# Experts 14 and 15 added by one-hot products on TensorE, the other experts' rows gathered during expert 15, in a two-layer encoder with a mixture of experts

## The edit

The results of experts 0 to 13 go to `y_rows` as before, but ScalarE multiplies them by the gate of their slot on the way out of PSUM; the gates are put in slot order by a product on TensorE. GpSimd gathers them once expert 15's gate product is done and expert 13's rows are stored. A token whose expert is 14 or 15 reads a row of zeros. VectorE adds the two gathered rows of each tile to x with plain additions, tiles 0 and 1 ahead of the splits of experts 14's and 15's results, tiles 2 and 3 behind. Those results stay in SBUF, split in high and low parts, and are multiplied by one-hot matrices (`picks`, made once per layer after expert 0) on TensorE; the sum for each tile lies in two PSUM banks and VectorE adds it to x. Expert 15's down product goes to banks 6 and 7 instead of 4 and 5. Chunk 0 of layer 1's weights is loaded after expert 13's rows are stored, chunk 1 after the early additions, chunk 2 after chunk 0 has been used; the high part of chunk 0 lies in two ring units and is made between the copies of experts 14 and 15. VectorE mixes the additions with the splits and normalizations of the next layer. The gate arithmetic moves ahead of the splits of expert 0's up weights. Some semaphores are merged.

```diff
@@ loads
                 if layer == 0:
-                    for s in range(3):
-                        load(1, s, qkv_use(1, s, 0), cols(qkv_w[1], s), KD)
+                    sp.wait_ge(y_written, 16 * GATHERED + 16)
+                    load(1, 0, qkv_use(1, 0, 0), cols(qkv_w[1], 0), KD)
...
+                if layer == 0:
+                    sp.wait_ge(early_added, TT)
+                    load(1, 1, qkv_use(1, 1, 0), cols(qkv_w[1], 1), KD)
+                    sp.wait_ge(chunk_done[0], qkv_use(1, 0, 0))
+                    load(1, 2, qkv_use(1, 2, 0), cols(qkv_w[1], 2), KD)
@@ GpSimd
+                pool.wait_ge(slots_ready, layer + 1)
+                pool.wait_ge(unit_used, nth(GATE, NE - 1) + (UNITS * layer + 2))
+                pool.wait_ge(y_written, 16 * GATHERED * (layer + 1) + 16)
+                for t in range(TT):
+                    for a in range(2):
+                        pool.indirect_dma_start(y_got(layer, t, a), None, y_rows,
+                                                bass.IndirectOffsetOnAxis(ap=slot_of[:, a * TT + t:a * TT + t + 1], axis=0),
+                                                bounds_check=ZERO_ROW, oob_is_err=False).then_inc(y_loaded[t], 16)
...
-                pool.wait_ge(slots_ready, layer + 1)
-                pool.wait_ge(y_written, 16 * NE * (layer + 1) + 16)
-                for t in range(TT):
-                    for a in range(2):
-                        pool.indirect_dma_start(y_got_of[layer][:, t, a, :], None, y_rows,
-                                                bass.IndirectOffsetOnAxis(ap=slot_of[:, a * TT + t:a * TT + t + 1], axis=0),
-                                                bounds_check=NE * P - 1, oob_is_err=False).then_inc(y_loaded[t], 16)
@@ ScalarE
                     for n in range(2):
-                        act.activation(y_sb[:, n * CH:(n + 1) * CH], bank(2 + n), ACT.Copy).then_inc(y_copied, 1)
+                        act.activation(y_sb[:, n * CH:(n + 1) * CH], bank(2 + n), ACT.Copy,
+                                       scale=slot_gate[:, bass.ds(e, 1)]).then_inc(y_copied, 1)
...
+                def y_high(i, at):
+
+                    e = GATHERED + i
+                    act.wait_ge(unit_used, nth(DOWN, e) + (done + 2))
+                    for n in range(2):
+                        act.activation(rounded(y_part(i, 0)[:, n * CH:(n + 1) * CH]), bank(at + n), ACT.Copy,
+                                       scale=slot_gate[:, e:e + 1]).then_inc(y_copied, 1)
...
                 hidT_high(NE - 1)
-                results(NE - 2)
-                act.wait_ge(unit_used, done + UNITS)
-                act.activation(y_last[:, 0:CH], bank(4), ACT.Copy).then_inc(y_copied, 2)
-                act.wait_ge(y_copied, 2 * NE * (layer + 1))
-                act.wait_ge(y_end_copied, layer + 1)
-                act.dma_start(y_rows[(NE - 1) * P:NE * P], y_last).then_inc(y_written, 16)
+                y_high(0, 2)
+                if layer == 0:
+                    w_high(1, 0, 0)
+                    w_high(1, 0, 1)
+                y_high(1, 6)
...
-                if layer == 0:
-
-                    act.wait_ge(y_written, 16 * NE + 16)
-                    w_high(1, 0, 0)
-                    w_high(1, 0, 1)
@@ VectorE
                 unit_low(GATE, 0, 0, 1)
+                dve.wait_ge(gate_exps, 2 * (layer + 1))
...
+                for a in range(2):
+                    dve.tensor_tensor(gate_hot[a], e_hot[a], bc(gate[:, a], NE), ALU.mult).then_inc(hits_ready, 1)
                 unit_low(UP, 0, 0, 0)
+                xT_lower(0)
                 unit_low(UP, 0, 0, 1)
-                xT_lower(0)
+                full(7)
+                dve.tensor_copy(slot_gate, bank(7, NE)).then_inc(slot_gate_ready, 1)
...
                 expert(0, 0, first=True)
+                for i in range(2):
+                    dve.tensor_tensor(picks[i], iota.unsqueeze(1).to_broadcast([P, TT, P]), bc(tok_from[:, i], P),
+                                      ALU.is_equal).then_inc(hits_ready, 1)
...
-                dve.wait_ge(unit_used, done + UNITS)
-                dve.tensor_copy(y_last[:, CH:D], bank(5)).then_inc(y_end_copied, 1)
+
+                def early_add(t):
+
+                    dve.wait_ge(y_loaded[t], 32 * (layer + 1))
+                    link(dve.tensor_tensor(x[:, t, :], x[:, t, :], y_got(layer, t, 0), ALU.add))
+                    dve.tensor_tensor(x[:, t, :], x[:, t, :], y_got(layer, t, 1), ALU.add).then_inc(early_added, 1)
+
+                def y_low(i, at):
+
+                    e = GATHERED + i
+                    for n in range(2):
+                        dve.wait_ge(y_copied, 2 * e + (2 * NE * layer + n + 1))
+                        dve.scalar_tensor_tensor(rounded(y_part(i, 1)[:, n * CH:(n + 1) * CH]), bank(at + n), slot_gate[:, e:e + 1],
+                                                 read_rounded(y_part(i, 0)[:, n * CH:(n + 1) * CH]), ALU.mult, ALU.subtract
+                                                 ).then_inc(y_split, 1)
+
+                early_add(0)
+                y_low(0, 2)
+                early_add(1)
+                y_low(1, 6)
+                early_add(2)
+                early_add(3)
...
+                def last_add(t):
+
+                    dve.wait_ge(sums_full, TT * layer + t + 1)
+                    dve.wait_ge(early_added, TT * layer + t + 1)
+                    dve.tensor_tensor(x[:, t, :].rearrange("p (n c) -> p n c", n=2), psum[:, SUM_BANK[t]:SUM_BANK[t] + 2, :],
+                                      x[:, t, :].rearrange("p (n c) -> p n c", n=2), ALU.add).then_inc(x_done, 1)
+
+                last_add(0)
+                last_add(1)
                 if layer == 0:
                     w_low(1, 0, 0)
+                    norm(2, 0)
+                last_add(2)
+                if layer == 0:
+                    hT_low(1, 0)
+                    norm(2, 1)
+                last_add(3)
+                if layer == 0:
+                    hT_low(1, 1)
+                    norm(2, 2)
+                    hT_low(1, 2)
+                    norm(2, 3)
                     w_low(1, 0, 1)
-                for t in range(TT):
-                    dve.wait_ge(y_loaded[t], 32 * (layer + 1))
-                    link(dve.scalar_tensor_tensor(x[:, t, :], y_got_of[layer][:, t, 0, :], gate[:, 0, t:t + 1], x[:, t, :],
-                                                  ALU.mult, ALU.add))
-                    dve.scalar_tensor_tensor(x[:, t, :], y_got_of[layer][:, t, 1, :], gate[:, 1, t:t + 1], x[:, t, :],
-                                             ALU.mult, ALU.add).then_inc(x_done, 1)
-                    if layer == 0 and t:
-                        norm(2, t - 1)
-                    if layer == 0 and t > 1:
-                        hT_low(1, t - 2)
-                if layer == 0:
-                    norm(2, TT - 1)
-                    hT_low(1, TT - 2)
-                    hT_low(1, TT - 1)
+                    hT_low(1, 3)
@@ TensorE
+                pe.wait_ge(hits_ready, 6 * layer + 4)
+                fill(7, counted=False)
+                for a in range(2):
+                    for t in range(TT):
+                        ins = pe.matmul(bank(7, NE), hits[a][:, t, :].bitcast(F32), gate_hot[a][:, t, :],
+                                        start=a == 0 and t == 0, stop=a == 1 and t == TT - 1)
+                ins.then_inc(bank_full[7], 1)
...
-                down(NE - 1, 1, first=True, to=4)
+                down(NE - 1, 1, first=True, to=6)
...
+                def add_up(i, t):
+
+                    pe.wait_ge(y_split, 4 * layer + 2 * i + 2)
+                    for part in range(2):
+                        for n in range(2):
+                            ins = pe.matmul(bank(SUM_BANK[t] + n), picks[i][:, t, :], rounded(y_part(i, part)[:, n * CH:(n + 1) * CH]),
+                                            start=i == 0 and part == 0, stop=i == 1 and part == 1)
+                    if i == 1:
+                        ins.then_inc(sums_full, 1)
+
+                pe.wait_ge(hits_ready, 6 * layer + 6)
+                for t in range(3):
+                    add_up(0, t)
+                for t in range(3):
+                    add_up(1, t)
+                add_up(0, 3)
+                add_up(1, 3)
```

More of the change, by code:

```diff
@@ L36 @@
 EPS = 1e-6
-N_PARAM = 16
+N_PARAM = 17
 HIGHEST = 3e38
@@ L43 @@
 FAR_ROW = 1 << 20
+GATHERED = NE - 2
+ZERO_ROW = GATHERED * P
 TILE_COLS = P // ROWS
@@ L153, in further_dve @@
     return 2 * q + (ROWS_LISTED + 1 + ("xT", "hid").index(step))
+OVER_ADDED = ROWS_LISTED + 2 * NE * MORE
 def further_pe(q, step):
@@ L283, in build @@
         beyond = cut(2, TT)
+        slot_gate = cut(NE)
+        tok_last, tok_from = cut(2), cut(2, TT)
+        gate_hot = [e_logit, chosen]
         def view(name):
@@ L314, in build @@
         hits = [hits_all[:, a] for a in range(2)]
-        y_last = xg
```

(85 more changed lines are left out.)

39 lines of the change are left out of this document (21 added, 18 removed).

## The program it belongs to

```python
g_prob = jax.nn.softmax((xt @ wr_g + br_g).astype(f32), axis=-1)
g_p, g_idx = lax.top_k(g_prob, 1)                   # one of 4 groups
e_l, e_idx = lax.top_k(e_in, TOP_K_INNER)           # two of its 4 experts
gate = jax.nn.softmax(e_l, axis=-1) * g_p
expert = g_idx * EXPERTS_PER_GROUP + e_idx
...
hid = jax.nn.silu(xb @ w_gate[e]) * (xb @ w_up[e])  # 1024 -> 512
return hid @ w_down[e]                              # 512 -> 1024
...
y = jnp.zeros_like(xt).at[slot_tok].add(ys * slot_w[:, None].astype(ys.dtype))
x = x + y
```

## Where the time went without the edit

| what | value |
|---|---|
| median of 3 runs | 1274.71 us |
| the profiled execution's own time | 1277.06 us |
| its span | 1275.2 us |
| TensorE matmul busy (PE) | 1150.7 us, 90% |
| VectorE (DVE) | 836.4 us, 66% |
| ScalarE (ACT) | 739.1 us, 58% |
| GpSimd (POOL) | 235.5 us, 18% |
| share of PE in the chain that ended last | 84% |
| DVE, DMA, ACT, POOL in that chain | 5%, 3%, 3%, 1% |
| mean granted TensorE clock | 0.952 |

### Profiler output for the unedited kernel

One profiled execution on the slowest core, in us unless ns is written; L12 is line 12 of the kernel. 1 busy time (PEld: TensorE's weight loads), 2 busy tenths in 40 slices (PEclk: granted clock), 3 DMA queues, 4 the chain that ended last, 5 costly groups with the idle time before them and its releaser, 6 DMA issues.

```text
span 1275.2 us, 16829 instructions
## 1 busy us (share of the span) xinstructions
PE 1150.7 (90%) x5788; PEld 926.7 (73%) x5788; DVE 836.4 (66%) x973; ACT 739.1 (58%) x945; POOL 235.5 (18%) x244
## 2 busy tenths in 40 slices
PE   5999999897799999999399998998959999999991
PEld 4878766586678888888278885666847788888880
DVE  4333176534698888988453324887356989888883
ACT  4333276525288787787233434777254877878760
POOL 3503555001111011110410071321010111101102
PEclk9999999896799999999789999999978999999996
DMA  9633243075499999999803140100847999999946
GB/s 296 178 106 122 71 113 87 23 273 187 171 349 392 391 390 372 398 390 340 282 32 132 67 144 32 44 30 9 321 142 244 351 392 393 392 388 381 392 185 231
DMA packets 131571, 294.32 MB, mean 231 GB/s; under 512 B 14408, under 2 KB 20696, under 8 KB 131520
## 3 DMA queue, kind: packets, MB, share of 16 engines
q1 hardware_dynamic: 113552, 253.57, 55.4%
q10 hardware_dynamic: 10928, 22.73, 4.6%
q0 software_dynamic: 7040, 17.34, 4.2%
HBM read 278.37 MB, written 23.62 MB: 237 GB/s over the span
## 4 chain that ended last, share of the span: by engine, by line
PE 84%; DVE 5%; ACT 3%; issue 3%; DMA 3%; POOL 1%; SPq 0%; POOLq 0%; ACTq 0%; DVEq 0%
PE psum L1702 28%; PE psum L2022 27%; PE psum L2047 13%; PE psum L2007 2%; PE psum L1887 2%; PE psum L1823 2%; PE psum L1722 1%; PE psum L1729 1%; PE psum L1795 1%; PE psum L1903 1%; PE psum L1807 1%; PE psum L2030 1%; PE psum L1894 1%; PE psum L1676 1%; POOL ring L799 1%
## 5 line engine op out<-in xcount | busy, mean ns | idle before, releaser
L2022 PE MATMUL psum<-ring_rounded,work_rounded 128*128 128x512 f32 x512 | 201.3, 393 | 0.0
L1702 PE MATMUL psum<-work_rounded,hT_rounded 128*128 128x512 f32 x480 | 189.7, 395 | 2.7 <-DVE ring_rounded L1214 2.7
L1702 PE MATMUL psum<-work_rounded,h_rounded 128*128 128x512 f32 x448 | 175.9, 393 | 0.0
L1702 PE MATMUL psum<-ring_rounded,hT_rounded 128*128 128x512 f32 x416 | 163.4, 393 | 0.0
L2047 PE MATMUL psum<-down_hi_rounded,work_rounded 128*128 128x512 f32 x480 | 156.1, 396 | 0.0
L1465 DVE TENSOR_TENSOR ring_rounded<-ring,down_hi_rounded 128x2048 fp32r<-128x2048 f32 x60 | 134.8, 2289 | 31.1 <-ACT down_hi_rounded L1092 31.1
L1214 DVE TENSOR_TENSOR ring_rounded<-ring,work_rounded 128x2048 fp32r<-128x2048 f32 x30 | 69.0, 2302 | 124.2 <-ACT work_rounded L841 124.2
L1465 DVE TENSOR_TENSOR ring_rounded<-ring,h_rounded 128x2048 fp32r<-128x2048 f32 x64 | 143.8, 2289 | 0.7 <-ACT h_rounded L1092 0.7
L1465 DVE TENSOR_TENSOR ring_rounded<-ring,hT_rounded 128x2048 fp32r<-128x2048 f32 x64 | 143.8, 2285 | 0.0
L1092 ACT ACTIVATE h_rounded<-ring 128x2048 fp32r<-128x2048 f32 x64 | 119.1, 1917 | 4.3 <-DMA h_rows<-h 4.3
L841 ACT ACTIVATE work_rounded<-ring 128x2048 fp32r<-128x2048 f32 x30 | 57.3, 1914 | 108.7 <-PE psum L1702 103.5
(11 more groups left out here) (197 smaller groups left out, 2042.8 us busy)
## 6 DMA issues: line engine op xcount, KB each, us to landing
ring<-in_moe_w_gate SPq DMA_DIRECT2D x64, 1024.0 KB, 11.2
ring<-in_moe_w_up SPq DMA_DIRECT2D x64, 1024.0 KB, 13.3
ring<-in_moe_w_down SPq DMA_DIRECT2D x64, 1024.0 KB, 13.4
y_rows<-work ACTq DMA_DIRECT2D x32, 512.0 KB, 6.9
ring<-in_na_w_qkv SPq DMA_DIRECT2D x12, 1024.0 KB, 10.8
ring<-in_diff_w_qkv SPq DMA_DIRECT2D x12, 1024.0 KB, 7.5
ring<-in_na_w_o SPq DMA_DIRECT2D x4, 1024.0 KB, 6.2
h_rows<-h ACTq DMA_DIRECT2D x8, 512.0 KB, 5.7
```

Of the source, the lines that this page charges most:

```text
L1702: ins = pe.matmul(bank(b0 + t), rounded(l), rounded(r[:, k, :]), start=b == 0 and k == 0 and n == 0, stop=b == 1 and k == 3 and n == 2)
L2022: ins = pe.matmul(bank(to), rounded(l[:, k, :]), rounded(r), start=k == 0 and n == 0, stop=k == KD - 1 and n == 2)
```

## Timing with the edit

New time over old: 0.9896, so faster.

The changed kernel took 1261.39 us (median of 4 runs, 1259.99 to 1264.84) against 1274.41 us before (median of 4, 1272.91 to 1275.99): 13.0 us less. The ratio is 0.9896 with a 95% interval of 0.987 to 0.9922, which is 9.9 to 16.6 us. Run again with the experiments, on another occasion, the same kernel took 1260.23 us (1256.96 to 1263.26) against 1277.37 us, ratio 0.9855, 0.9819 to 0.9891: 17.1 us less. The profiled execution of the changed kernel took 1260.63 us, its span is 1258.8 us; the one before took 1277.06 us with a span of 1275.2 us.

The account below looks back on a forecast made before the run. Where the change acts, a serial chain was taken to bound the kernel; the change takes the last store and gathers off it. Terms: 11.6 + 7.7 - 2.6 - 0.3 = 16.4 us less, so 1258.3 us, range 1254 to 1264.

Parts of the forecast that it names:

- The end of layer 1: After layer 1's last product: splits 2.0 us, early additions 4.9, last additions 5.1, store 4; 11.6 us less.
- The start of layer 1's projections: At layer 0's end, the projections' equivalent start without gaps comes near 640.4 instead of 648.1 us: 7.7 us less.
- The one-hot comparisons: Two 128x512 comparisons ahead of expert 2's splits, where VectorE is back to back, make PE wait: about 1.3 us per layer.
- the front of the expert stage: Gate arithmetic moved to the front meets idle time; 0.3 us more allowed in all.
- The way it might have gone wrong: Layer 0, expert 15: gathers meet held-back chunk, ScalarE's weight copies wait, projections stall: 1279 us; slower given 0.04.

## Looking back

### Why the prediction held, and which term was mis-sized

**The outcome.** The kernel was forecast at 1258.3 us, 16.4 us under the time before, and measured at 1261.39 us, 13.0 us under it; a second set of runs gave 17.1 us. The forecast lies inside the measured interval of 9.9 to 16.6 us, near its upper end. The main cause is that the gathers of the experts' rows run during expert 15 instead of after it: with the gathers alone put back behind the last product the kernel took 1285.4 us against 1260.2 us for the changed kernel beside it, 25.2 us more, and was slower than the kernel before (ratio 1.0063). The one-hot products are what lets them start early, since the rows of experts 14 and 15 no longer pass through DRAM; that follows from the code and was not tried by itself. That their store and their copy are gone pays for the extra additions and no more: with the late gathers the end of layer 1 took 27.8 us, against 27.6 us before. The 25.2 us are more than the gain over the kernel before. Part of that lies in layer 0, where the new order leaves VectorE idle while it waits for exposed gathers: with them the first projection product came 33.2 us after the last expert's, where the kernel before, whose VectorE split weights in that wait, took 27.5 us.

**The end of layer 1: forecast 11.6 us less, measured 11.9.** The forecast summed two copied and split halves, four early additions of tiles 2 and 3, four additions out of PSUM and the store. The trace shows these, back to back on VectorE, 15.7 us from the last product to the end instead of 27.6 us. Two misses cancel in it. Copies and splits were forecast at 2.0 us and took 2.7 us, because tile 1's early additions, held up 2.17 us by their gathers, still stood ahead of the last split; the last additions and the store were forecast at 5.1 and 4 us and took 4.6 and 3.6 us. So the gathers are not wholly off the path: they reach it through those additions. That VectorE's chain is the limit there is shown by putting the additions of tiles 0 and 1 behind the splits as well: the last additions then started 4.1 us later in layer 1 and 4.7 us later in layer 0, 8.8 us in all of the 10.8 us that the kernel took more.

**The start of layer 1's projections: forecast 7.7 us less, measured 8.1.** The first product was forecast 19.9 us after the last expert's product (636.7 - 616.8) and started 20.2 us after it. The 8.1 us are for the start that the products would have had without gaps (the unbroken stretch less the 24 products ahead of it, 5.46 us), which moved from 31.3 to 23.1 us behind it. Here too one miss covers another: the forecast took the first products at the slow pace of the kernel before, 12 in 4.55 us at a granted clock of 0.62, and they took 3.68 us at 0.75, after TensorE's shorter wait.

**The one-hot comparisons: forecast 1.3 us more in each layer, measured 1.2.** They stand in VectorE's back-to-back splits ahead of expert 2. Moving them to expert 15's stage, where VectorE waits, took the chain there back from 14.55 to 13.34 us, its length before. They can cost more. TensorE idles longer ahead of expert 2 for them, and the seven traces show what its clock did then. With the comparisons in that place the granted clock from 45 to 56 us after the hits (the comparisons that give each token its slot), where expert 2 begins, was 1.00 in seven of ten stages (five traces of two layers) and 0.84 in three; those three took 303.8 to 303.9 us from hits to the last product, the seven 301.5 to 302.2 us. Without them there, in the kernel before and the one with them moved, it was 1.00 in all four. Ten and four stages are too few to call the comparisons the cause.

**The mis-sized term: the front of the expert stage.** The forecast said that the gate arithmetic moved to the front "meets idle time" and allowed 0.3 us in all. It priced VectorE's part and left out TensorE's: the product that puts the gates in slot order waits for that arithmetic and stands ahead of expert 0's transposes. The chain of waits of the changed kernel in layer 0:

```profile
319.73 0.37 DVE small L1612 x2
...
320.15 3.60 PE psum L2091 x16
323.75 0.95 PE psum L2101 x4
```

The product takes 3.60 us in both layers and ends 10.8 us after the hits, where the rows of expert 0 had let the transposes start 9.9 us after them in both layers before. From the hits to expert 0's first weight product it took 13.12 us in each layer instead of 12.45 and 12.36 us: 1.4 us in all, not 0.3. No run took the gate product away by itself; with the comparisons moved, 0.5 and 0.6 us of the longer stretch from hits to the last product stayed, which is near the 0.7 us in each layer.

**The sum.** By the traces: 11.9 + 8.1 - 2.4 - 1.4 = 16.2 us, beside the forecast's 16.4; that the two sums agree so closely is luck, since an error of 1.1 us at the front of the expert stage is made up by small ones of the other sign in the other three terms. The rest up to the 13.0 us of the first medians is scatter: the router's 32 products, which the change doesn't touch, took between 3.66 and 6.66 us in seven traces, at a granted clock between 0.94 and 0.50, and the profiled execution before, with the slow form in layer 0, was 2.7 us above its median. Between the two profiled spans, 1275.2 and 1258.8 us, the clock of the router stage made 3.2 us less in layer 0 and 3.9 us more in layer 1, each with the transposes ahead of the products, and layer 0's router stage began 0.5 us earlier behind a first weight load that landed 0.8 us earlier, so these three all but cancel. So stretches of two traces settle a term of 1 us that the medians of 4 runs, which spread over 3 to 6 us, can't, as long as the granted clock is the same in both.

**The way it might have gone wrong** was that gathers and the held-back chunk meet during expert 15 and hold up ScalarE. They do meet, with 4 MB and 2 MB, but ScalarE's weight copies (3.72 us) start right behind its copy of expert 14's result and end before the last product does. The chunk's wait for the store keeps the store at 4.8 us: with that wait taken away the store took 7.8 us and the last additions of layer 0 came 1.2 to 1.5 us later; the medians (1263.78 and 1260.23 us, with overlapping intervals) don't part the two kernels. Whether the later loads of chunks 1 and 2 cost anything wasn't tried by itself; the projections run without a gap from 643.65 for 504 products in 114.28 us, against 114.25 us before.

### What to carry to other kernels

Where a stage ends with a store, a gather of what was stored and a reduction, ask which producers really have to be waited for: keep the last ones' results on chip, add them by a small product, and let the gathers of all others run beside the last compute. What is left is then a chain on one engine, and every operation that can be put ahead of the last product is worth nearly its full duration there. Ask also what that engine did in the old wait, since the new order may leave the wait empty if it comes back. Price a small product by what stands behind it in its engine's order, and read terms of 1 us from matched stretches of two traces at the same granted clock.

### What the runs showed of the hardware

GpSimd takes longer to issue a gather while VectorE splits weights in SBUF. The timeline of GpSimd in layer 1 of the changed kernel, the third line beside the last split of 2.28 us and the fourth behind it:

```profile
1227.71 2.49 POOL L806 DMA_INDIRECT ring<-y_rows,slot_of  x1 [27.52 <-DMA y_rows<-work]
1230.51 1.90 POOL L806 DMA_INDIRECT ring<-y_rows,slot_of  x1 [0.30 <-issue]
1232.71 2.88 POOL L806 DMA_INDIRECT ring<-y_rows,slot_of  x1 [0.30 <-issue]
1235.90 0.99 POOL L806 DMA_INDIRECT ring<-y_rows,slot_of  x1 [0.31 <-issue]
```

With the gathers behind the last product, where VectorE splits no weights, seven of the eight took 0.99 us in layer 0 and all eight in layer 1. The Trainium skill (SBUF — State Buffer, "SBUF: two separate sides") states that GpSimd and VectorE share a port pair, and that whichever starts first holds it for its whole instruction: any operation of GpSimd, and of VectorE one in a two-port mode, or one with two SBUF inputs if GpSimd's operation reads SBUF. The trace agrees for the splits: they have two SBUF inputs and last 2.29 us, and issues beside them grow by 0.9 to 1.9 us. Beside the early additions, which have two SBUF inputs as well, it doesn't show in the same way: an issue at 609.12 took 0.99 us and the addition that began beside it at 609.73 its usual 1.23 us. That this lock is the cause was not isolated. The hidden gathers are thus issued more slowly than the exposed ones; here VectorE idles 2.17 us ahead of tile 1's addition, and the last split starts 1.4 us after ScalarE's copy begins (1244.54 - 1243.12), against 0.7 us where no early addition stood ahead of it (1248.86 - 1248.13).

An issue's end is not the landing: with the gathers behind the last product the first was issued in 0.99 us, and the first addition, which needs two, started 6.6 us after it began. The Trainium skill (Perfetto Trace Analysis, "Summary: the profiler window per engine type") states that such an issue is shown only until its descriptors are generated, and the data movement not at all; the trace agrees.

TensorE's granted clock in the router stage was 0.50 in some executions while the engine was busy for the whole of the stretch (6.60 of 6.60 us, behind projections at full clock), and 0.80 to 0.94 in others of the same instructions:

```profile
300.40:304.20 3.80, 3.80 (x32) 3.75 (x31) 0.00 (x0) 2.47 (x3) 0.00 (x0) 0.88 1.01 397
931.80:935.50 3.70, 3.70 (x31) 3.61 (x30) 0.00 (x0) 2.43 (x3) 0.00 (x0) 0.90 1.03 403
```

These are the two router stages of the kernel with all early additions behind the splits, in the view of stretches. What decides between the two forms was not found.
